# Layers written out, row scales moved behind the gate product, four weight pieces more loaded early, and products that nobody reads in TensorE's pauses

### What is the reference?

```python
for l in range(DEPTH):                       # 2 layers, 512 tokens of 1024
    h = rmsnorm(x, norm_mix[l])
    z = h @ w_in[l]                          # three mixers share one projection
...
    x = x + jnp.concatenate([ya, yb, yc], axis=-1) @ w_out[l]
    h = rmsnorm(x, norm_ffn[l])
    x = x + hier_moe(h, router_group[l], router_expert[l], expert_w_gate[l],
                     expert_w_up[l], expert_w_down[l])
return rmsnorm(x, norm_final)
```

```python
hb = jax.nn.silu(xb @ w_gate[e]) * (xb @ w_up[e])    # 1024 -> 512
return hb @ w_down[e]                                # 512 -> 1024
```

### What was edited?

- The two layers are written out one after the other in place of the loop on the chip.
- `raw`, the mixer's buffer for incoming weights, stays allocated through the layer, and four places of the ring of 19 lie in it. Pieces 8 to 11 are loaded at the end of the mixer, as soon as `raw` has been read; 12 to 18 in the router block; none waits for the gather.
- Gathered rows go to TensorE unscaled, in two buffers that take turns. The row scale is applied to the gate product in ScalarE's silu (`scale=`) and to the up product in VectorE's multiplication.
- `hit` is made in two halves, and `found` begins on the first.
- `idle_products` puts 128x512 products, whose result nobody reads, ahead of TensorE's waits: 1 at the mixer's start and 1 after each four turned row tiles, 6 and 4 in the router block, and 1, 3, 2 and 1 at the expert block's start.

```diff
+def idle_products(pe, T, ident, bank, n):
+    for _ in range(n):
+        pe.matmul(bank[:], ident, T["x"][:, 0, 0:512], start=True, stop=True)
...
             for half in range(2):
+                sp.wait_ge(sem["lo_split"], KT * (N_IN + 1 + half))
+                for n in range(IN_ARENA + IN_RAW * half, IN_ARENA + IN_RAW * (half + 1)):
+                    load_piece(sp, l, T, args, sem, n)
                 c = slice(512 * half, 512 * half + 512)
...
+            idle_products(pe, T, ident, pz[3], 1)
             for i in range(2 * TT):
...
                 turn_rows(i)
+                if i % TT == TT - 1:
+                    idle_products(pe, T, ident, pz[3], 1)
...
-            for n in range(IN_ARENA, BEFORE):
+            for n in range(IN_MIXER, BEFORE):
                 load_piece(sp, l, T, args, sem, n)
...
+            idle_products(pe, T, cst("ident"), side[2], 6)
             pe.wait_ge(sem["both_ready"], 1)
...
             last.then_inc(sem["counted"], 1)
+            idle_products(pe, T, cst("ident"), side[2], 4)
...
-BEFORE = 15
+IN_RAW = 2
+IN_MIXER = IN_ARENA + 2 * IN_RAW
+BEFORE = SLOTS
...
-            sp.wait_ge(sem["gathered"], 16)
-            for n in range(BEFORE, SLOTS):
-                load_piece(sp, l, T, args, sem, n)
...
+            pool.wait_ge(sem["weights_found"], 1)
             for q in range(1, PAIRS):
-                pool.wait_ge(sem["rows_scaled"], q)
+                pool.wait_ge(sem["gathered"], 16 * q)
+                if q >= 2:
+                    pool.wait_ge(sem["xh_turned"], q - 1)
                 gather(q)
...
             def turn_x(q):
-                pe.wait_ge(sem["rows_scaled"], q + 1)
+                pe.wait_ge(sem["gathered"], 16 * q + 16)
...
-            pe.wait_ge(sem["hit_ready"], 1)
+            idle_products(pe, T, ident, pz[3], 1)
             for n in range(2 * TT):
+                if n % TT == 0:
+                    pe.wait_ge(sem["hit_ready"], n // TT + 1)
                 last = pe.matmul(found[:, 0:NE], hit[:, n, :], T["at"][:, n, 0:NE], start=(n == 0),
                                  stop=(n == 2 * TT - 1))
             last.then_inc(sem["tokens_found"], 1)
+            idle_products(pe, T, ident, pz[3], 3)
             pe.wait_ge(sem["gates_ready"], 1)
...
             last.then_inc(sem["weights_found"], 1)
+            idle_products(pe, T, ident, pz[3], 2)
             turn_x(0)
+            idle_products(pe, T, ident, pz[3], 1)
             pe.wait_ge(sem["xs_ready"], 1)
...
-                act.activation(act_g[CAP:P, :], gu[e % 2][0:CAP, :], ACT.Silu).then_inc(sem["silu_done"], 1)
+                if e == 0:
+                    act.wait_ge(sem["scales_found"], 1)
+                act.activation(act_g[CAP:P, :], gu[e % 2][0:CAP, :], ACT.Silu, scale=scale_all[0:CAP, e:e + 1]).then_inc(sem["silu_done"], 1)
...
-            def scale_rows(q):
...
-                act.activation(xh[:], xg[:], ACT.Copy, scale=scale_of[:, q:q + 1]).then_inc(sem["rows_scaled"], 1)
...
-                dve.tensor_tensor(hid[CAP:P, :], act_g[CAP:P, :], gu[e_par][CAP:P, :],
-                                  ALU.mult).then_inc(sem["hid_ready"], 1)
+                dve.scalar_tensor_tensor(hid[CAP:P, :], gu[e_par][CAP:P, :], scale_all[CAP:P, e:e + 1], act_g[CAP:P, :],
+                                         ALU.mult, ALU.mult).then_inc(sem["hid_ready"], 1)
...
-        with nc.Fori(0, DEPTH) as l:
+        for l in range(DEPTH):
             mixer_block(nc, l, T, args, cst, sem)
```

More of the change, by code:

```diff
@@ L288, in sb @@
         def sb(name, shape, dt=F32):
-            return ctx.enter_context(nc.sbuf_tensor(name, [P] + shape, dt))
-        raw = sb("raw", [2, KT, 512])
+            return ctx.enter_context(nc.sbuf_tensor(f"{name}_{l}", [P] + shape, dt))
+        raw = T["raw"]
         w_hi = sb("w_hi", [RING, 512], F32R)
@@ L1353, in place @@
     n = n % SLOTS
-    return T["arena"][:, HALF_W * n:HALF_W * (n + 1)] if n < IN_ARENA else T["e_raw"][:, n - IN_ARENA, :]
+    if n < IN_ARENA:
+        return T["arena"][:, HALF_W * n:HALF_W * (n + 1)]
+    if n < IN_MIXER:
+        i, half = divmod(n - IN_ARENA, IN_RAW)
+        return T["raw"][:, i, :, :].rearrange("p k n -> p (k n)")[:, HALF_W * half:HALF_W * (half + 1)]
+    return T["e_raw"][:, n - IN_MIXER, :]
 UNITS_OF = [(0, "up", 0), (0, "up", 1)]
@@ L1405, in sb @@
         def sb(name, shape, dt=F32):
-            return ctx.enter_context(nc.sbuf_tensor(name, [P] + shape, dt))
-        xg = sb("xg", [D])
+            return ctx.enter_context(nc.sbuf_tensor(f"{name}_{l}", [P] + shape, dt))
+        xg_own = sb("xg", [D])
         xs = sb("xs", [KT, P])
-        with nc.sbuf_tensor("hit", [P, 2 * TT, P], F32R) as hit:
+        with nc.sbuf_tensor(f"hit_{l}", [P, 2 * TT, P], F32R) as hit:
             pass
-        xh = sb("xh", [D])
+        xg = [xg_own, sb("xg_hit", [D])]
         idx = sb("idx", [PAIRS], I32)
@@ L1425, in small @@
             return T["arena"][:, spare_at[0] - n:spare_at[0]]
-        token_of, empty, scale_of = small(PAIRS), small(PAIRS), small(PAIRS)
+        token_of, empty = small(PAIRS), small(PAIRS)
         weight_of, scale_all = small(NE), small(NE)
@@ L1464, in gather @@
             def gather(pair):
-                pool.indirect_dma_start(xg[:], None, T["rows"],
+                pool.indirect_dma_start(xg[pair % 2][:], None, T["rows"],
                                         bass.IndirectOffsetOnAxis(ap=idx[:, pair:pair + 1], axis=0),
                                         bounds_check=S - 1, oob_is_err=False).then_inc(sem["gathered"], 16)
-            pool.memset(xg[:], 0.0).then_inc(sem["rows_cleared"], 1)
+            pool.memset(xg[0][:], 0.0).then_inc(sem["rows_cleared"], 1)
             pool.wait_ge(sem["rows_cleared"], 1)
@@ L1473, in _ @@
             gather(0)
+            pool.wait_ge(sem["weights_found"], 1)
             for q in range(1, PAIRS):
-                pool.wait_ge(sem["rows_scaled"], q)
+                pool.wait_ge(sem["gathered"], 16 * q)
+                if q >= 2:
+                    pool.wait_ge(sem["xh_turned"], q - 1)
                 gather(q)
-            pool.wait_ge(sem["rows_scaled"], PAIRS)
+            pool.wait_ge(sem["xh_turned"], PAIRS)
             pool.dma_reset(range(sem["gathered"].num, sem["gathered"].num + 1))
@@ L1531, in turn_x @@
             def turn_x(q):
-                pe.wait_ge(sem["rows_scaled"], q + 1)
+                pe.wait_ge(sem["gathered"], 16 * q + 16)
                 for kt in range(KT):
-                    last = pe.transpose(xT[:, P * kt:P * kt + P], xh[:].rearrange("p (f k) -> p k f", k=KT)[:, kt, :],
+                    last = pe.transpose(xT[:, P * kt:P * kt + P], xg[q % 2][:].rearrange("p (f k) -> p k f", k=KT)[:, kt, :],
                                         ident)
@@ L1616, in high @@
                                    scale=weight_of[rows, b:b + 1]).then_inc(sem["y_hi_ready"], 1)
-            def scale_rows(q):
[L1620 to L1624, removed]
-                act.activation(xh[:], xg[:], ACT.Copy, scale=scale_of[:, q:q + 1]).then_inc(sem["rows_scaled"], 1)
             act.preload_act_table(ACT.Silu)
-            scale_rows(0)
             silu(0)
             for b in range(NE - 1):
-                if b % 2 == 0 and b < NE - 2:
-                    scale_rows(b // 2 + 1)
                 silu(b + 1)
@@ L1709, in _ @@
             dve.sem_inc(sem["combined"], 2)
-            dve.tensor_tensor(hit[:], spread(cst("rows"), 2 * TT), each(rk, P), ALU.is_equal).then_inc(sem["hit_ready"], 1)
+            for n in (0, TT):
+                dve.tensor_tensor(hit[:, n:n + TT, :], spread(cst("rows"), TT), each(rk[:, n:n + TT], P),
+                                  ALU.is_equal).then_inc(sem["hit_ready"], 1)
             dve.wait_ge(sem["tokens_found"], 1)
@@ L1740, in _ @@
             link(dve.tensor_copy(scale_all[:], weights[:, 2 * NE:3 * NE]))
[L1741 to L1744, removed]
+            dve.tensor_tensor(scale_all[:], scale_all[:], weights[:, 3 * NE:4 * NE],
+                              ALU.add).then_inc(sem["scales_found"], 1)
             link(dve.tensor_copy(weight_of[:], weights[:, 0:NE]))
@@ L1762, in _ @@
             norm_inverse(dve, T, sem)
-EXPERT_SEMS = (["used", "idx_ready", "rows_cleared", "xh_turned", "rows_scaled", "gates_ready", "weights_found", "scales_found", "gathered", "xs_ready", "hit_ready", "tokens_found",
+EXPERT_SEMS = (["used", "idx_ready", "rows_cleared", "xh_turned", "gates_ready", "weights_found", "scales_found", "gathered", "xs_ready", "hit_ready", "tokens_found",
                 "silu_done", "hid_ready", "hid_turned", "hs_ready", "y_hi_ready", "y_lo_ready", "back_ready",
@@ L1787, in trunk @@
         sb("arena", [16512])
+        sb("raw", [2, KT, 512])
         T["final_w"] = T["arena"][:, 4 * HALF_W:4 * HALF_W + D]
@@ L1860, in trunk @@
         restart()
-        with nc.Fori(0, DEPTH) as l:
+        for l in range(DEPTH):
```

(8 more changed lines are left out.)

### What did one profiled run look like?

The page is one execution under the profiler, slowest core; times in us unless marked ns, Lnnn a source line. Parts: engine busy times, 40 slices in busy tenths (PEclk is TensorE's granted clock), DMA queues, the critical chain, the costliest instruction groups (busy, mean ns, idle before and its releaser), DMA issues. The chain is left out here.

```text
span 1613.4 us, 19844 instructions
## 1 busy us (share of the span) xinstructions
PE 1476.3 (92%) x7576; PEld 848.0 (53%) x7576; DVE 756.1 (47%) x1520; ACT 465.7 (29%) x844; POOL 48.4 (3%) x54
## 2 busy tenths in 40 slices
PE   5999999689999999999789999994999999989995
PEld 5788887533434343343377788884343434434332
DVE  3575556324534444334446746644244444533435
ACT  5534544312121211211244445533111112121112
POOL 1000000000000000000010000000000000000000
PEclk9999999889999999999989999997999999999998
DMA  6212117499999999999451212155999999999994
GB/s 213 92 57 80 42 52 287 158 386 418 420 419 418 419 418 419 419 420 419 203 197 40 79 59 92 53 235 214 409 418 419 419 420 418 419 420 418 420 419 176
DMA packets 87845, 463.95 MB, mean 288 GB/s; under 512 B 11200, under 2 KB 24256, under 8 KB 38336
## 3 DMA queue, kind: packets, MB, share of 16 engines
q1 hardware_dynamic: 83136, 454.22, 69.4%
q0 software_dynamic: 4608, 8.40, 1.4%
HBM read 464.67 MB, written 6.29 MB: 292 GB/s over the span
## 5 line engine op out<-in xcount | busy, mean ns | idle before, releaser
L1497 PE MATMUL pz<-e_raw,xs 128*64 128x512 f32 x1184 | 294.9, 603 | 13.0 <-DMA e_raw<-in_expert_w_up 13.0
L1670 DVE TENSOR_TENSOR x<-x,side 128x512 f32<-128x512 f32 x256 | 163.9, 683 | 266.0 <-PE side L1527 266.0
L1497 PE MATMUL pz<-arena,xs 128*64 128x512 f32 x864 | 225.0, 615 | 9.4 <-DMA arena<-in_expert_w_up 6.6
L1615 ACT ACTIVATE y_hi<-pz,arena 64x512 fp32r<-64x512 f32 x128 | 87.3, 682 | 325.3 <-PE side L1527 223.3
L1497 PEld LDWEIGHTS pz<-e_raw,xs 128*64 128x64 f32 x1184 | 88.0, 138 | 162.7 <-issue 160.1
L489 PE MATMUL pz<-w_hi,a_hi 128*128 128x384 f32 (+1 forms) x448 | 169.6, 379 | 3.7 <-ACT arena L795 1.7
L1604 ACT ACTIVATE act_g<-pz 64x512 f32<-64x512 f32 x64 | 37.7, 589 | 444.0 <-PE pz L1497 444.0
L489 PE MATMUL pz<-w_hi,a_lo 128*128 128x384 f32 (+1 forms) x448 | 162.2, 362 | 0.0
L489 PE MATMUL pz<-w_lo,a_hi 128*128 128x384 f32 (+1 forms) x448 | 161.7, 361 | 0.0
L937 DVE SCALAR_TENSOR_TENSOR w_lo<-raw,norm_w,w_hi 128x384 fp32r<-128x384 f32 (+1 forms) x128 | 81.4, 646 | 153.8 <-ACT w_hi L749 153.5
L1686 DVE SCALAR_TENSOR_TENSOR y_lo<-pz,arena,y_hi 64x512 fp32r<-64x512 f32 x128 | 96.0, 750 | 96.6 <-ACT y_hi L1615 94.5
(11 more groups left out here) (264 smaller groups left out, 1633.6 us busy)
## 6 DMA issues: line engine op xcount, KB each, us to landing
e_raw<-in_expert_w_gate SPq DMA_DIRECT2D x74, 1024.0 KB, 26.7
e_raw<-in_expert_w_up SPq DMA_DIRECT2D x74, 1024.0 KB, 27.0
e_raw<-in_expert_w_down SPq DMA_DIRECT2D x72, 1024.0 KB, 27.4
arena<-in_expert_w_down SPq DMA_DIRECT2D x56, 1024.0 KB, 27.0
arena<-in_expert_w_gate SPq DMA_DIRECT2D x54, 1024.0 KB, 27.0
arena<-in_expert_w_up SPq DMA_DIRECT2D x54, 1024.0 KB, 26.2
raw<-in_w_in SPq DMA_DIRECT2D x12, 1536.0 KB, 6.8
raw<-in_w_out SPq DMA_DIRECT2D x4, 2048.0 KB, 7.8
```

The costliest lines, as they stand in the source:

```text
L1497: last = pe.matmul(gu[e_par][CAP * w:CAP * w + CAP, :], xs[:, kt, CAP * e_par:CAP * e_par + CAP], source[w][:, 512 * k:512 * k + 512], sta ...
L1615: act.activation(y_hi[CAP * par:CAP * par + CAP, 512 * c:512 * c + 512], yp[rows, :], ACT.Copy, scale=weight_of[rows, b:b + 1]).then_inc(s ...
L1670: dve.tensor_tensor(to, to, sum_of(q, i), ALU.add).then_inc(sem["combined"], 1)
```

### How fast was the old version?

| | |
|---|---|
| median of 3 runs | 1616.03 us (1612.98 to 1617.96) |
| the profiled execution | 1615.47 us, span 1613.4 us |
| mean granted TensorE clock | 0.962 of full |
| PE busy | 92% |
| DVE busy | 47% |
| ACT busy | 29% |
| DMA | 288 GB/s mean; 418 to 420 GB/s in most slices of the expert blocks |

### Did it help?

Faster: a run takes 0.59% less time than it did.

| | before | changed |
|---|---|---|
| median | 1616.03 us (7 runs) | 1605.86 us (7 runs, 1602.35 to 1609.26) |
| ratio to before | | 0.9941, 95% interval 0.9928 to 0.9953 |
| the profiled execution | 1615.47 us | 1602.35 us |
| mean granted TensorE clock | 0.962 | 0.982 |

The kernel is 0.6% faster. The profiled execution of the changed kernel is the fastest of its seven, so its trace shows some 3 us more than the medians do.

A forecast was written before the change was run, and what follows sets the result against it. The prediction saw TensorE and DMA limits close together in the expert blocks, with the gain in an earlier start: 10 to 11 us over both layers plus 2 to 3 between them, 13 us in sum, giving 1603 us, range 1595 to 1611.

The forecast's parts named there:

- the steady stretch keeps its length and is bound by both engines nearly alike: Expert blocks: TensorE busy 315.09 of 320 us, DMA at 419 GB/s; almost no bytes or products removed, so length stays.
- loading early gives almost nothing alone, and the earlier release gives the gain: Expert block start: ring full earlier, but the next transfer still waits for the first unit's place, 339.97 us before.
- 5 to 6 us per layer off the chain to the first release: From the scaling to the first unit's release of its ring place: some 5 to 6 us less per layer, 10 to 11 in all.
- The first gate and up unit: First expert products, 334.45 to 339.97 us: 5.5 us becomes about 3.7 at full clock, 1.8 less per layer.
- The turned rows: Expert block start: 1.97 us takes about half if the clock stays up; 3 us saved together with the small products.
- The mask in halves: Expert block start: half of the hit mask made earlier gives 0.5 us per layer.
- The two groups of eight small products: Expert block start: about half the time (1.97 us for the second) at full clock; 3 us saved together with turned rows.
- The wait behind the weights product: Before the turned rows: with the scaling out, a 2.13 us wait goes, of which two idle products take back 1 to 1.8.
- 2 to 3 us between the layers: Between the layers, 5.23 us with issue alone before VectorE starts: without the loop's branch 2 to 3 us go, once.
- the unread products keep the clock up: Expert block start: with the clock up, turned rows and small products save 3 us, first unit 1.8, per layer.
- The way to the other side: Clock at half before idle products start, delaying barrier and first unit: some 8 us per layer more, near 1628 us; slower 0.05.

### Why was the prediction right on the time, and where its steps were off?

The forecast was 1603 us, 13 us less; measured were 1605.86 us, 10.2 us less, inside the range of 1595 to 1611.

**The main cause.** Two parts had to come together: the next transfer of weights follows the first place that comes free in the full ring, and that place comes free 3.2 and 3.6 us earlier per layer (32.64 and 32.19 us behind the mixer's last logits, 35.86 and 35.75 before), while the ring is already full by then. (With the unread products left out it still comes free 2.1 and 1.5 us earlier, at 33.75 and 34.21 us.) From about 3 us behind it the DMA engines run at 419 GB/s until the last piece has landed, some 12 us before the block's end, so in the traces the block ends 4.7 and 4.3 us earlier per layer. With the four pieces loaded late again, all else as changed, the gain vanished (1615.39 us, ratio 1.0000): by an estimate from the bytes moved, those four pieces ended some 5 us behind the release, and the blocks were 5.1 and 4.5 us longer. With the early pieces alone in the kernel before there was no gain either (1615.78 us, ratio 1.0001). With the early pieces, the unscaled rows and the mask in halves, but with the loop kept and no unread products, the kernel took 1611.30 us (ratio 0.9974, 0.9960 to 0.9988): early pieces and an earlier release gain together, where each gained nothing alone. To this the written-out layers add once some 4 us: 1.60 us in place of 5.42 between the norm and the second mixer.

**Step: the steady stretch keeps its length and is bound by both engines nearly alike.** The forecast counted on a stretch as long as before. Right in the main: 419 GB/s and TensorE more than 98% busy before and after. What the prediction left open, the runs settled: the transfers bound it. Where four pieces were late and TensorE was not, the block grew by 5.1 and 4.5 us. It didn't keep quite its length either: 458.36 and 459.34 us from the first release on, against 459.81 and 460.09, 1.4 and 0.8 us less. The early pieces alone made it 459.43 and 459.17 us; what shortened the first layer's block by another 1.1 us was not shown.

**Step: loading early gives almost nothing alone, and the earlier release gives the gain.** The first half was right (1.0001 for the early pieces alone). The second half was said too simply. Neither does it alone: an early release without early pieces gave 1.0000. The forecast counted the early pieces as worth nearly nothing, where without them the rest of the change was worth nothing.

**Step: 5 to 6 us per layer off the chain to the first release.** This term was too large; it measured 3.2 and 3.6 us. Its parts, as the forecast lists them (2.13 less 1 to 1.8, 3, 0.5 and 1.8 us), add up to 5.6 to 6.4 us rather than 5 to 6. The first gate and up unit, 1.8 us by the forecast, went from 5.52 and 5.63 to 3.69 us in both layers, as forecast. The turned rows went from 1.97 to 1.05 and 1.16 us. The mask in halves gave its 0.5 us: `found` starts 0.95 and 0.91 us behind the start of the expert block in place of 1.50 and 1.44. What failed is the rest:

- The two groups of eight small products were to run at full clock. In the first layer TensorE had nothing to do for 1.9 us at the entry of the expert block, and the clock was at half again from 322.6 us (a granted clock of 0.79 in that microsecond, then 0.50 up to 329 us). `found` ended 3.26 us behind the block's start, against 3.39 before and 2.84 with the unread products left out. In the second layer the clock stayed at 1.00 there, `found` took 1.22 us in place of 1.89 and ended at 2.13 us in place of 3.33.
- The wait behind the weights product, 2.13 us, did not go. From the end of the weights product to the turned rows it is 1.61 us in the first layer and 2.75 in the second, against 2.13 and 2.15. (The product itself was 0.6 and 0.9 us faster.) Behind the scaling stood another wait, the landing of the gather. Where an engine waited for it in these kernels, it was in use 4.9 to 7.0 us behind its issue; with the unread products left out, TensorE waited there for the gather alone. What the forecast did not ask is what the gather itself waits for. In the second layer it was issued at 1113.87 us and used at 1120.10. The DMA share was 0.94 or more up to 1118 us, 0.56 in the next microsecond and 0.05 in the one after. So it seems to land only with the last of the weight pieces queued before it; no run tested this.
- The unread products took time off the chain too. The six of the router block let the expert block begin 0.5 and 0.65 us later, about what the mask in halves had saved. The two in front of the turned rows took 1.93 us in both layers, where the forecast had 1 to 1.8; in the second layer the gather landed later still, so they cost nothing there.

**Step: 2 to 3 us between the layers.** Too small: the stretch went from 5.42 to 1.60 us. The second mixer's first projection product also came 7.8 us behind its first VectorE work instead of 8.7 (over the eight traces 7.4 to 8.7 written out, 8.7 to 9.0 with the loop). By the times, writing out is worth 0.2% with the unread products in (0.9961 against 0.9941) and 0.4% without them (0.9974 against 0.9932), so 3 to 7 us, with intervals of about 2 us on each ratio. The Trainium skill, "Runtime: NRT & Kernel Launch", section "Instruction fetch mechanics", says that a taken branch to a target outside the fetched pages stalls the sequencer until its page is fetched. The traces agree with the place: in the four traced kernels with the loop VectorE waited there 4.77 us or more, for nothing that the profile shows, and in the four written-out ones the distance was 1.60 us. That it is the fetch, and not another part of the loop's end, was not shown.

**Step: the unread products keep the clock up.** The forecast counted 4.8 us per layer on the clock, less 1 to 1.8 us for the two products in the way. In the traces they shorten the way to the end of a block by 1.1 and 1.2 us, and in the times nothing can be seen: without them the kernel took 1604.08 us, ratio 0.9932, against 0.9941 with them, and with the loop kept 0.9974 against 0.9961. The two comparisons point opposite ways. Whether they are worth 2 us or nothing stays open; that the gain hangs on them is ruled out. The Trainium skill, "TensorE: Matmul & The Clock Gate", Part 1, says that the throttled state is the default and activity releases it. The traces agree: before, the granted clock was 0.50 from 308 us on, with TensorE idle most of the time up to 334 us, and rose during the first gate and up products (0.92 from 338 to 339 us); after, it came back during the unread products.

**The way to the other side.** The forecast's worst case was a clock at half before the unread products start. It was indeed at half when the six of the router block began (0.50 from 309 us on; in the second layer 0.50 from 1098 us on). They took 6.79 and 6.94 us and held up the counting products by 0.6 and 0.7 us. The 8 us per layer that this was priced at did not come, since the clock was back at full by 313 us and 1101 us, during these products. (The 1628 us given for it doesn't follow either: 16 us on top of the forecast are 1619 us, on top of the kernel before 1632 us.)

**The 3 us between trace and medians.** The traced pair differs by 13.2 us, the medians by 10.2. The mixers, which the change hardly touches, took between 281.2 and 285.9 us from their first projection product to the last logits in the eight traces, with short stretches at half clock at changing places; a microsecond or two of difference in one pair of traces says nothing about the kernels.

### What carries over to other kernels?

Where transfers run without a pause, ask when the first of them can start and whether everything ahead of it has landed by then. Both conditions must hold; here each alone gained nothing. When an instruction is taken out of a chain, look for the next thing that was about to end there (here a gather), for it sets the new length. Count what products that only keep the clock up hold back, all along the chain: here, in the first layer, the clock gave 2.8 us on the turned rows and the first unit, and 1.7 us were lost ahead of them, most of it before the two products that stood in front of the turned rows.

### What did the runs show of the hardware that was not expected?

- In the first layer of the changed kernel TensorE's clock fell to half behind 3.7 us of products and a pause of 1.9 us, 0.5 us after products had begun again. It fell there in all four traces with unread products. In the second layer, with a pause of 1.7 us, it stayed up in all four. What sets the two apart was not shown.
- The end of a loop over a long body left 4.95 to 6.10 us between norm and next work, against 1.60 us when written out.
- After a pause the DMA engines took 2 to 3 us from the first issue to their full rate (74, 172 and 377 GB/s in successive microseconds).
- Executions of one kernel spread by some 6 to 10 us (1611.47 to 1619.47 in 27 runs of the kernel before), so that 6 to 12 executions of each don't settle a difference of 2 us between two kernels.
